# Attention values as two column tiles, row sums by GpSimd additions

**Profiler page.** How to read it: one execution, slowest core, us unless ns; L and a number is a source line. 1 busy time by engine, 2 the same in 40 slices (tenths; PEclk the granted TensorE clock), 3 DMA queues, 4 the chain that set the end, 5 groups by cost and what they waited for, 6 DMA issues and landing times.

```text
span 2264.2 us, 28511 instructions
## 1 busy us (share of the span) xinstructions
PE 2102.9 (93%) x10589; PEld 1702.8 (75%) x10589; DVE 1371.0 (61%) x1515; ACT 980.7 (43%) x1294; POOL 352.6 (16%) x378
## 2 busy tenths in 40 slices
PE   5889999999999999989999687999999999989994
PEld 2656788888888888878778574668788878778783
DVE  2656466576656733558889675552434454569896
ACT  3745421411221122328788565542422223348783
POOL 3300000000000001004455312000000000025462
PEclk8979999999999999989999887999999999999997
DMA  7010044444456432249999541103334343279994
GB/s 286 1 51 15 19 153 141 117 126 135 125 149 212 122 112 87 82 160 377 380 370 376 198 148 47 28 10 85 93 93 107 94 120 118 92 269 365 355 382 168
DMA packets 234983, 360.53 MB, mean 159 GB/s; under 512 B 22176, under 2 KB 163712, under 8 KB 233472
## 3 DMA queue, kind: packets, MB, share of 16 engines
q1 hardware_dynamic: 210368, 308.14, 41.1%
q0 software_dynamic: 19328, 32.08, 4.2%
q10 hardware_dynamic: 5184, 18.88, 2.1%
HBM read 353.69 MB, written 36.78 MB: 172 GB/s over the span
## 4 chain that ended last, share of the span: by engine, by line
PE 78%; DVE 9%; DMA 6%; ACT 4%; issue 2%; SPq 1%; ACTq 0%; DVEq 0%; POOL 0%; POOLq 0%
PE ps L664 30%; PE ps L654 24%; PE ps L666 7%; PE ps L893 4%; DMA RING<-in_moe_w 2%; DMA MGZ<-in_mod_w 2%; PE ps L1121 2%; PE ps L852 1%; PE ps L678 1%; PE ps L841 1%; PE ps L877 1%; DVE WS L1831 1%; PE ps L878 1%; PE ps L879 1%; PE ps L744 1%
## 5 line engine op out<-in xcount | busy, mean ns | idle before, releaser
L664 PE MATMUL ps<-HTH,WS 128*128 128x512 f32 x1664 | 581.7, 397 | 6.0 <-DVE WS L1831 5.9
L664 PEld LDWEIGHTS ps<-HTH,WS 128*128 128x128 f32 x1664 | 312.4, 188 | 83.8 <-DVE WS L1831 9.6
L664 PE MATMUL ps<-HTL,WS 128*128 128x512 f32 x832 | 326.5, 392 | 0.0
L1365 ACT ACTIVATE WS<-RAWB 128x1536 fp32r<-128x1536 f32 (+1 forms) x122 | 156.6, 1284 | 337.6 <-PE ps L666 119.3
L654 PE MATMUL ps<-HTH,MGH 128*128 128x512 f32 x1024 | 289.9, 407 | 9.2 <-DVE MGH L2234 5.2
L1831 DVE TENSOR_TENSOR WS<-RAWB,WS 128x1536 fp32r<-128x1536 f32 (+1 forms) x122 | 183.3, 1502 | 149.3 <-ACT WS L1365 149.0
L654 PE MATMUL ps<-HTL,MGH 128*128 128x512 f32 x896 | 259.5, 396 | 0.0
L654 PEld LDWEIGHTS ps<-HTH,MGH 128*128 128x128 f32 x1024 | 195.1, 195 | 52.2 <-issue 5.0
L666 PE MATMUL ps<-HTH,WS 128*128 128x256 f32 x832 | 233.3, 280 | 0.0
L1591 ACT ACTIVATE HTH<-RING 128x2048 fp32r<-128x2048 f32 x100 | 191.1, 1911 | 76.4 <-DMA RING<-in_moe_w 58.8
L654 PEld LDWEIGHTS ps<-HTL,MGH 128*128 128x128 f32 x896 | 164.6, 188 | 33.0 <-issue 0.4
(11 more groups left out here) (338 smaller groups left out, 3616.3 us busy)
## 6 DMA issues: line engine op xcount, KB each, us to landing
RING<-in_moe_w SPq DMA_DIRECT2D x300, 512.0 KB, 7.9
RAWB<-in_w_in SPq DMA_DIRECT2D x112, 512.0 KB, 4.2
MGZ<-in_mod_w SPq DMA_DIRECT2D x80, 512.0 KB, 4.0
RAWB<-in_w_branch SPq DMA_DIRECT2D x64, 256.0 KB, 4.5
MGZ<-y_rows SPq DMA_DIRECT2D x20, 512.0 KB, 6.3
RAWB<-in_w_o SPq DMA_DIRECT2D x16, 512.0 KB, 3.6
HTF<-in_mod_w SPq DMA_DIRECT2D x6, 1024.0 KB, 14.7
h_rows<-BR ACTq DMA_DIRECT2D x10, 512.0 KB, 4.7
```

The source lines that it names most:

```text
L664: last = mm(psb(pair)[:, 0:SEQ], a[:, k0 + k, :], b[:, k, 0:SEQ], start=go, stop=end)
L1365: act_f(parts(s, words(s))[0], raw_slab(r, words(s)), ACT.Copy).then_inc(S("w_hi"), 1)
```

**Starting point.**

- time, median of 3 runs: 2261.22 us (2256.38 to 2263.84)
- span of the profiled execution: 2264.2 us
- TensorE busy: 2102.9 us (93%)
- VectorE busy: 1371.0 us (61%)
- ScalarE busy: 980.7 us (43%)
- GpSimd busy: 352.6 us (16%)
- attention in the first layer, 132 to 264 us: TensorE, VectorE, ScalarE, GpSimd busy: 125.49, 72.57, 66.63, 0.00 us
- attention in the second layer, 1404 to 1513 us: the same: 106.93, 58.60, 54.83, 0.00 us

**Reference program.**

```python
def block_attention(q, k, v):
    ...
        s = jnp.einsum('bhqd,bhkd->bhqk', qi, k, preferred_element_type=jnp.float32) * ATTN_SCALE
        pr = jax.nn.softmax(s, axis=-1).astype(v.dtype)
        return jnp.einsum('bhqk,bhkd->bhqd', pr, v)
...
# QK_DIM = 96, V_DIM = 64, N_HEADS = 8
```

**Modification.** Each value product becomes two, one for each half of the queries (HQ = 256). Their stationary matrix is the 64 value columns alone; the first half's output goes to partitions 0 to 63 of the PSUM bank, the second half's to partitions 64 to 127, in the same columns. GpSimd adds the exponentials of a head's six units (five additions of 128x512), and one more product per half with 64 columns of ones, into the other columns of the bank, makes the row sums of a head. The context unit makes its sums with ones directly, on TensorE. Value products are issued two units at a time: units 0 and 1 behind the scores of unit 2, units 2 and 3 behind those of unit 4, and so on. The read-out is made per half, in twice as many copies, and stands two units later. The columns of ones and the memsets that filled them are gone.

```diff
@@ signals
+"sum_ps" by head; "p_add": H * (AT - 1)
@@ v_tile
-            n = 3 * VD * (H // 2)
+            n = 2 * VD * (H // 2)
@@ TensorE: values
                     if u < AT:
-                        last = mm(bank(4 + h % 2), v_tile(u)[:, h // 2, v0:v0 + P], pt, start=(u == 0), stop=(u == AT - 1))
+                        for q in range(2):
+                            last = mm(bank(4 + h % 2)[q * VD:(q + 1) * VD, 0:HQ], v_tile(u)[:, h // 2, v0:v0 + VD],
+                                      pt[:, q * HQ:(q + 1) * HQ], start=(u == 0), stop=(u == AT - 1))
                     else:
                         for i in range(AT - LT):
-                            last = mm(bank(6)[:, 0:CTX], v_tile(LT + i)[:, h // 2, v0:v0 + P], pt[:, i * CTX:(i + 1) * CTX],
-                                      start=(i == 0), stop=(i == AT - LT - 1))
+                            for q in range(2):
+                                last = mm(bank(6)[q * VD:(q + 1) * VD, 0:P], v_tile(LT + i)[:, h // 2, v0:v0 + VD],
+                                          pt[:, i * CTX + q * P:i * CTX + (q + 1) * P], start=(i == 0), stop=(i == AT - LT - 1))
+                        for i in range(AT - LT):
+                            for q in range(2):
+                                last = mm(bank(6)[q * VD:(q + 1) * VD, P:2 * P], ones[:, 0:VD],
+                                          pt[:, i * CTX + q * P:i * CTX + (q + 1) * P], start=(i == 0), stop=(i == AT - LT - 1))
                     last.then_inc(S("pv"), 1)
+
+                def sums(h):
+
+                    pe.wait_ge(S("p_add"), at("p_add", l, (h + 1) * (AT - 1)))
+                    for q in range(2):
+                        last = mm(bank(4 + h % 2)[q * VD:(q + 1) * VD, HQ:2 * HQ], ones[:, 0:VD],
+                                  prob_sum(h)[:, q * HQ:(q + 1) * HQ], start=True, stop=True)
+                    last.then_inc(S("sum_ps"), 1)
@@ TensorE: order in a head
-                        if h or u:
-                            values(*divmod(h * NU + u - 1, NU))
+                        if u == 0 and h:
+                            for v in range(4 if NT == LT else AT, NU):
+                                values(h - 1, v)
+                        if u in (2, 4, 6):
+                            values(h, u - 2)
+                            values(h, u - 1)
+                        if u == 2 and h:
+                            sums(h - 1)
                         if u < LT and h + 1 < H:
                             row_max(h + 1, u)
...
-                values(H - 1, NU - 1)
+                for v in range(4 if NT == LT else AT, NU):
+                    values(H - 1, v)
+                sums(H - 1)
@@ ScalarE: head_out
-                    act.wait_ge(S("pv"), at("pv", l, (h + 1) * NU))
+                    act.wait_ge(S("sum_ps"), at("sum_ps", l, h + 1))
...
+                    for q in range(2):
+                        b, t0_ = bank(4 + h % 2)[q * VD:(q + 1) * VD, :], q * HQ // P
+                        last = act_f(oT[o0:o0 + VD, c, q * HQ:(q + 1) * HQ], b[:, 0:HQ], ACT.Copy)
+                        last = act_f(r[o0:o0 + VD, t0_:t0_ + HQ // P, :], b[:, HQ:2 * HQ].rearrange("p (t q) -> p t q", q=P), ACT.Copy)
+                        if NT > LT:
+                            b = bank(6)[q * VD:(q + 1) * VD, :]
+                            last = act_f(oT[o0:o0 + VD, c, SEQ + q * P:SEQ + (q + 1) * P], b[:, 0:P], ACT.Copy)
+                            last = act_f(r[o0:o0 + VD, LT + q, :], b[:, P:2 * P], ACT.Copy)
@@ ScalarE: order in a head (the exponential also waits until GpSimd has read the buffer)
-                        if u == 1 and h:
+                        if u == 3 and h:
                             head_out(h - 1)
@@ GpSimd
-            value_ones()
...
+                def prob_add(h, u):
+
+                    n, g = h * (AT - 1) + u, h * len(score_units(NT)) + u
+                    pool.wait_ge(S("probs"), at("probs", l, g + 1))
+                    if u == 1 and h >= 2:
+                        pool.wait_ge(S("sum_ps"), at("sum_ps", l, h - 1))
+                    if u > 1:
+                        pool.wait_ge(S("p_add"), at("p_add", l, n - 1))
+                    pool.tensor_tensor(prob_sum(h), probs[(g - 1) % PR] if u == 1 else prob_sum(h), probs[g % PR], ALU.add)\
+                        .then_inc(S("p_add"), 1)
+
+                for h in range(H):
+                    for u in range(1, AT):
+                        prob_add(h, u)
```

More of the change, by code:

```diff
@@ L30 @@
 SEQ = 512
+HQ = SEQ // 2
 CTX = 256
@@ L130, in signals @@
     by_unit = "probs s_ps pv"
-    by_head = "neg_tr neg_row o_sb"
+    by_head = "neg_tr neg_row o_sb sum_ps"
     by_block = "aT_ps aT_sb aT_lo a_sb h1_ps h_ps put sil y_ps y_sb"
@@ L135, in signals @@
         **dict.fromkeys(by_unit.split(), H * len(score_units(AT))), **dict.fromkeys(by_head.split(), H),
-        **dict.fromkeys(("mx_ps", "negmax"), H * AT), "o_n": BC, **dict.fromkeys(by_block.split(), blocks),
+        **dict.fromkeys(("mx_ps", "negmax"), H * AT), "p_add": H * (AT - 1), "o_n": BC, **dict.fromkeys(by_block.split(), blocks),
         **dict.fromkeys(("g_prod", "g_ps", "g_sig"), 4 * KD), **dict.fromkeys(("qkT", "qk_hi", "qk_tr"), rounds),
@@ L249, in v_tile, with prob_sum @@
         def v_tile(t):
-            n = 3 * VD * (H // 2)
+            n = 2 * VD * (H // 2)
             o = AT * 2 * H * QK + t * n
             a = MGZ[:, o:o + n] if t < LT else BR[:, 2 * BC * TOK - (AT - t) * n:2 * BC * TOK - (AT - t - 1) * n]
-            return a.rearrange("p (c n) -> p c n", n=3 * VD)
+            return a.rearrange("p (c n) -> p c n", n=2 * VD)
+        def prob_sum(h):
+            o = AT * 2 * H * QK + LT * 2 * VD * (H // 2) + h % 2 * SEQ
+            return MGZ[:, o:o + SEQ]
         c_vec = scP[:, :].rearrange("p (k v) -> p k v", v=2)
@@ L1289, in keys_out @@
                         act_f(raw[t % RB][:, 0, 4 * j:4 * j + 4, 0:NOPE], kv[:, :, 0:NOPE], ACT.Copy)
-                        act_f(v_tile(t).rearrange("p c (s e) -> p c s e", s=3)[:, 2 * j:2 * j + 2, 0:3:2, :],
+                        act_f(v_tile(t).rearrange("p c (s e) -> p c s e", s=2)[:, 2 * j:2 * j + 2, :, :],
                               kv.rearrange("p (c s) e -> p c s e", s=2)[:, :, :, NOPE:P], ACT.Copy).then_inc(S("up_sb"), 1)
@@ L1412, in head_out @@
                 def head_out(h):
-                    act.wait_ge(S("pv"), at("pv", l, (h + 1) * NU))
+                    act.wait_ge(S("sum_ps"), at("sum_ps", l, h + 1))
                     c, o0 = h // 2, h % 2 * VD
-                    s0 = VD - o0
                     r = row_sums(c)
[L1417 to L1421, removed]
+                    for q in range(2):
[6 more added lines that the diff above has]
+                            last = act_f(r[o0:o0 + VD, LT + q, :], b[:, P:2 * P], ACT.Copy)
                     last.then_inc(S("o_sb"), 1)
@@ L1436, in _ @@
                             act.wait_ge(S("pv"), at("pv", l, g - PR + 1))
+                            h_, u_ = divmod(g - PR, NU)
+                            if u_ < AT:
+                                act.wait_ge(S("p_add"), at("p_add", l, h_ * (AT - 1) + max(u_, 1)))
                         act_f(probs[g % PR], bank(2 + g % 2), ACT.Exp).then_inc(S("probs"), 1)
@@ L2375, in rope_rows @@
                 pool.dma_start(T[:, 1536:1792], A["rope"].rearrange("p s t e -> p (s t e)")).then_inc(S("par_r"), 16)
-            def value_ones():
-                for t in range(AT):
-                    pool.memset(v_tile(t)[:, :, VD:2 * VD], 1.0)
             parameters(0)
             rope_rows()
-            pool.wait_ge(S("mod_used"), KD)
-            value_ones()
             for l in range(DEPTH):
@@ L2488, in _ @@
                     parameters(l + 1)
-                    pool.wait_ge(S("x_new"), at("x_new", l, NT))
-                    value_ones()
         return len(sems)
```

**Outcome.** The kernel needs nearly the same time, 0.35% more.

The changed kernel takes 2268.76 us (median of 15 runs, 2262.88 to 2277.45), the kernel before 2261.22 us (median of 15 runs, 2250.91 to 2267.97). The ratio is 1.0035, with a 95% interval of 1.0023 to 1.0046: slower by about 7.5 us, outside the predicted range. The profiled execution is the shortest of the fifteen (2262.88 us), so its span alone, 2261.1 us, does not show the loss; the stages have to be compared.

The account below looks back on a forecast made before the run. TensorE was taken to bound the attention stage: 27 us saved, less 9 for waits, 3 for the ends and 5 for weight loads and switching, net about 10 us, giving 2251 us, range 2236 to 2266.

Parts of the forecast that it names:

- That TensorE bounds the attention, and the values are its largest part: Attention stage: the chain of waits runs through TensorE's products almost without a break, value products alone holding 36.8% of it.
- That the two tiles run at the same time, and halve a unit: Attention value products: four passes over 256 columns on two overlapping tiles cost 0.43 us a latent unit, where 0.86 stood.
- The context unit: Attention, first layer: its sixteen short passes cost some 1.7 us, 0.85 us more than before the change.
- Weight loads and switching between tile shapes, 5 us: Attention on TensorE, both layers: loading weights and changing between tile shapes takes 5 us off the gain.
- 27 us forecast as gained: Attention, sixteen heads: 89 us of value products, context unit and sums falls to 62 us, before waits and switching.
- I estimate 0.7 us a head in the first layer and 0.4 us in the second, 9 us: Attention: with values in pairs nothing fills units 1, 3 and 5; waits for row maximum and shift row cost 9 us.
- GpSimd's additions are off the path: Attention: GpSimd's five additions, 6.4 us a head of about 14, do not lengthen the path.
- the 3 us forecast for the two ends: Attention, last head of both layers: sums wait for a GpSimd addition of 1.27 us and a longer read-out, 3 us.
- The strongest way to slower: Attention: tiles do not overlap or shape switches drain the array; values save nothing, other costs add 25 us: 2286 us.

**Why the prediction was wrong.**

The main cause of the measured loss: issuing the value products two units at a time takes away what TensorE did while VectorE reduced the row maximum and while ScalarE and VectorE made the copies that its next products need, and the tiles do not give back as much. With that order alone, and the wide products kept (512 columns through 128 columns of values and ones), the kernel took 2281.74 us against 2261.05, 20.7 us more; the tiles and the sums by GpSimd, in the same order, give 13.0 us of it back (2281.74 to 2268.76). The 7.7 us that are left are the loss, 7.5 us in the medians. The loss is not the order's alone, though: with the tiles issued one unit at a time, in the old order, the kernel took 2271.07 us, no less than the change. Regular heads are then 0.69 us (second layer) and 0.14 us (first layer) shorter than in the change, but not shorter than before: a change of tile shape for each lone unit, the sums and, in the second layer, a new wait for ScalarE use up what the tiles give.

**That TensorE bounds the attention, and the values are its largest part: right.** Before the change the chain of a second-layer head holds no wait longer than 0.07 us, and the wide values are 5.16 of its 12.68 us.

**That the two tiles run at the same time, and halve a unit: right in kind.** Eight passes over 256 columns took 1.01 us where two wide units took 1.72. The Trainium skill, in "TensorEngine Tiling (Array Packing)", section "Theoretical Speedup", gives up to 2x for a dimension of at most 64; the trace shows 1.72 / 1.01 = 1.7. The context unit was even forecast too dear: sixteen short passes took 1.03 us, not 1.7, since two short passes on different tiles overlap too.

**"Weight loads and switching between tile shapes, 5 us": mis-sized, by more than three times.** That is what the prediction allowed for both layers. A pair of units would take 0.86 us by its columns and took 1.01, and the next full-shape product took 0.56 us behind tiles against 0.37 behind wide values: 0.34 us for each group of tile products. With three groups a head in the second layer and four in the first that is 8 x (3 + 4) x 0.34 = 19 us, an estimate from those rows. With it the tiles' part of the sum comes out: 27 us forecast as gained, less 19, with 5.4 us more for the cheaper context unit and 1.3 less for the ends, is 12 us, and 13.0 were measured. The same 0.34 us is the larger part of why tiles one unit at a time bring nothing: 0.58 us for the unit and 0.19 behind it, 0.77 against 0.86, saves 0.54 us on the six units of a head, the sums take 0.43, and a new wait of 1.23 us a head, for an exponential and a copy on ScalarE, takes the rest; those second-layer heads took 12.75 us against 12.68. The weight loads show where the time sits (the timeline of the changed kernel's weight loads: start us, us, engine, line, operation, count, idle before):

```profile
1437.80 0.63 PEld L900 LDWEIGHTS ps<-BR,MGZ 128*64 128x64 f32 x8 [0.35 <-issue]
...
1439.24 0.30 PEld L858 LDWEIGHTS ps<-QKH 96*128 96x128 f32 x2 [0.38 <-issue]
```

The last score product before the first of them began at 1437.48 us and streams for 0.23; the tiles' first weights (L900) are loaded at 1437.80, behind it and not under it, and the full shape's weights (L858, the row maximum) only at 1439.24, as the sums end (1439.31 by the chain). With wide values in the same order, the weights of that row-maximum product were loaded from 1450.55 us on, for a product whose turn came at 1451.14. The same page of the Trainium skill, section "Key Properties", says that changing the tiling mode drains TensorE; this trace agrees, in that the new weights come behind the old products. The price of a group here is the 0.34 us.

**"I estimate 0.7 us a head in the first layer and 0.4 us in the second, 9 us": this is the step that failed most.** This was the price of the order: a row maximum that waits for the 0.97 us reduction behind 0.7 us of scores, and the next head's transposes that wait for the shift row. Both waits came: the reduction stands on the chain once more in each head of the first layer and twice in the second, and the shift row holds the first layer's transposes for 1.0 us. But the sizes were guessed too small. With the order alone changed a regular head cost 1.36 us more in the first layer and 1.92 in the second, and the kernel 20.7 us more in place of 9. Three things were left out: about 0.16 us of issue on both sides of each reduction; that a product behind a wait takes 0.58 us in place of 0.35; and a wait that was not named, of the second layer's transposes at a head's start. They lost the values that had stood ahead of them and wait 1.38 us until ScalarE and VectorE have copied out the transposes before them, with only 0.7 us of scores to hide it. How much of this is the reduction was shown by shortening it from 0.95 to 0.42 us: the changed kernel fell from 2268.76 to 2252.98 us and its second-layer heads from 13.44 to 12.45, while the same cut in the kernel before left those heads at 12.67. In the attention of the traces the cut was worth 13.4 us to the change and 2.7 us to the kernel before, a difference larger than the whole loss. By the medians, each reckoned from the kernel before that ran beside it, the difference is smaller, 13.9 us and 8.3; in seven of the ten runs behind the 8.3 the granted clock was higher (0.965 to 0.967) than in the other three (0.961 to 0.962).

**"GpSimd's additions are off the path": right but for the end.** They took 1.33 us each and VectorE's operations kept their lengths. TensorE waited for them once, 1.31 us behind the last head of the second layer; in the first the context unit's products stood between, and no wait for GpSimd shows there. Of the 3 us forecast for the two ends less than half came.

**The strongest way to slower, tiles that do not overlap or a drain that eats their gain (2286 us), was not what happened**, though half of it holds: the switch eats 19 of the 27 us by the estimate above. The sum as forecast was 27 us gained, less 9 for waits, 3 for the ends and 5 for switching. Measured were 20.7 us for the order and 13.0 us net for the tiles with ends and switching (forecast 27 - 3 - 5 = 19). The two misses, 11.7 and 6 us, make up the 17.8 us between 2251 and 2268.76.

What stays open: whether the change would win with the wait removed in some other way than by a shorter reduction. With the short reduction in both kernels the change has the shorter heads (12.45 and 14.60 us against 12.67 and 14.88), and 3.5 us less attention in the traces, but the kernels' medians, 2252.98 and 2251.05 us, do not part them; seven of the latter's ten runs had a granted clock of 0.965 to 0.967, the former's eight 0.961 to 0.966.

**What to carry to other kernels.**

Before moving work on the bounding engine, ask which wait of the other engines it was hiding: a product that fills a 1.1 us wait is not free to be grouped elsewhere, even when the group is cheaper. Count a fixed price for each group of products with another tile shape (0.34 us here), so that column tiles want long groups; where long groups and filled waits exclude each other, as here, neither order wins. And try order and products apart: the order alone showed 20.7 us, where the change showed 7.5. Then look for new waits in each: tiles in the old order opened one of 1.23 us a head that neither theory had.

**What the runs showed of the hardware.**

A change between full-shape products and 64-column tiles costs about 0.15 us going in (1.01 us in place of 0.86 for a pair, 0.58 in place of 0.43 for one unit, the lower figures by the columns of the wide products) and 0.19 us coming out (0.56 in place of 0.37); in the trace the weights of the tiles are loaded at 1437.80 us, behind the last full-shape product (1437.48 and 0.23 us) and not under it. A full-shape product that starts after a wait of TensorE takes 0.58 us where the same product in an unbroken run takes 0.35. Sixteen passes over 128 columns on two tiles took 1.03 us, 0.064 each, below the 0.11 us of a full-shape transpose of that length (0.44 us for four). GpSimd ran 80 additions of 128x512 float32 (105 us) without a change in the length of VectorE's reductions (means of 954 and 955 ns).
